# Turning 12 of the 48 banks of cached keys beside the third tile of the recurrence

## What was changed

The transposes of slices 0, 1 and 2 of round 0 (12 banks) move from behind the recurrence to 12 points between the third tile's steps, one bank at each, in ring `W`; the first is the fourth point (`LATE_POINT`). ScalarE's copies of these banks into `KTS` move with them. Behind the recurrence `sample_scores(0)` now stands ahead of `fm_sums`, and slices 3 to 11 follow in their old order. VectorE's `latent_queries` moves from a point late in the third tile (`k == 11`) to its first (`k == 0`), and ScalarE waits for it before it writes slice 2.

```diff
@@ -152,6 +152,7 @@
 OD_ORDER = [7, 8, 9, 6, 2, 3, 0, 1, 4, 5]
 
 HEAD_POINTS = 3
+LATE_POINT, EARLY_KEYS = 3, 3
 ACT_TILES = (KD, 6)
 
 
@@ -721,7 +722,19 @@
                             ins = pe.matmul(b[32 * j:32 * j + 32, NB * g:NB * g + NB], QLP[0:96, 4 * g + j, k, :], C8T[0:96, k, :], start=(k == 0), stop=(k == 2))
                 close(V, ins, "scur")
 
-            points = itertools.count()
+            def keys_turned(n, j, ring):
+
+                u, k = n // 3, n % 3
+                sm, half = 4 * (u // 2) + j, u % 2
+                if k == 0:
+                    pe.wait_ge(ev(f"cache_kv_in{sm}_{half}"), 16 * 4)
+                    pe.wait_ge(ev(f"cache_krope_in{sm}_{half}"), 16 * 4)
+                b = ring.claim()
+                for i in range(4):
+                    ins = pe.transpose(b[0:96, P * i:P * i + P], CK[sm, 4 * half + i][:, 96 * k:96 * k + 96], ident)
+                close(ring, ins, f"kt{n}")
+
+            points, late = itertools.count(), itertools.count()
 
             def beside(tt, k=None, b=None):
 
@@ -734,6 +747,9 @@
                     if part_ == 1 and 0 < h <= MH:
                         attend(h - 1)
                 elif tt == 2:
+                    n, j = divmod(next(late) - LATE_POINT, 4)
+                    if 0 <= n < EARLY_KEYS:
+                        keys_turned(n, j, W)
                     if k == 12:
                         new_scores()
                 elif k == 0:
@@ -928,19 +944,10 @@
 
             pe.wait_ge(w_free, W.n)
 
-            def keys_turned(n):
-
-                u, k = n // 3, n % 3
-                g, half = u // 2, u % 2
+            def keys_of(n):
+
                 for j in range(4):
-                    sm = 4 * g + j
-                    if k == 0:
-                        pe.wait_ge(ev(f"cache_kv_in{sm}_{half}"), 16 * 4)
-                        pe.wait_ge(ev(f"cache_krope_in{sm}_{half}"), 16 * 4)
-                    b = A.claim()
-                    for i in range(4):
-                        ins = pe.transpose(b[0:96, P * i:P * i + P], CK[sm, 4 * half + i][:, 96 * k:96 * k + 96], ident)
-                    close(A, ins, f"kt{n}")
+                    keys_turned(n, j, A)
 
             def sample_scores(u):
 
@@ -980,21 +987,17 @@
                             ins = pe.matmul(b[f, 0:KVL], P8[:, g, pg, f], CK[4 * g + j, pg][:, 0:KVL], start=False, stop=(pg == NPG - 1))
                 close(V, ins, f"o8{g}")
 
-            keys_turned(0)
-            keys_turned(1)
+            sample_scores(0)
             fm_sums(OSQ1, cst("blk"), 4, False, "hn_var1", "hn_sq", A)
-            keys_turned(2)
-            keys_turned(3)
-            sample_scores(0)
-            for n in (4, 5, 6):
-                keys_turned(n)
+            for n in (3, 4, 5, 6):
+                keys_of(n)
             sample_scores(1)
             for n in (7, 8, 9):
-                keys_turned(n)
+                keys_of(n)
             sample_probs(0)
             sample_scores(2)
-            keys_turned(10)
-            keys_turned(11)
+            keys_of(10)
+            keys_of(11)
             sample_scores(3)
             sample_values(0)
             sample_probs(1)
@@ -1165,7 +1168,7 @@
                     if part_ == 2 and h < MH:
                         normalised(h)
                 elif tt == 2:
-                    if k == 11:
+                    if k == 0:
                         latent_queries()
                     if k == 12:
                         new_scores()
@@ -1429,7 +1432,11 @@
                     if part_ == 1 and 0 < h <= MH:
                         attend(h - 1)
                 elif tt == 2:
-                    pass
+                    n, j = divmod(next(late) - LATE_POINT, 4)
+                    if 0 <= n < EARLY_KEYS:
+                        if n == 2:
+                            act.wait_ge(ev("qlp_ready"), 1)
+                        plain(KTS[n][0:96, j, :], 512, 96)
                 elif k == 0:
                     sample_rows(0)
                 elif k == 1:
@@ -1505,10 +1512,8 @@
                 for part_, at in ((SCS[g], 2), (SCUR[:, g, :], 3)):
                     act.activation(part_, part_, ACT.Exp, bias=STS[:, g, 0:1], accum_out=STS[:, g, at:at + 1]).then_inc(ev("ps_exp"), 1)
 
-            keys_turned(0)
-            keys_turned(1)
             std(OSD1, WD, 64e-5, 4)
-            for n in range(2, 9):
+            for n in range(3, 9):
                 keys_turned(n)
             sample_exps(0)
             for n in range(9, 12):
```

## The program it belongs to

```python
def wkv7(r, w, k, v, a, b, S0):              # the recurrence, over 272 prompt positions
    def step(S, inp):
        r_t, w_t, k_t, v_t, a_t, b_t = inp
        sa = jnp.einsum('bhij,bhj->bhi', S, a_t)
        S = S * w_t[:, :, None, :] + sa[..., None] * b_t[:, :, None, :] + v_t[..., None] * k_t[:, :, None, :]
        return S, jnp.einsum('bhij,bhj->bhi', S, r_t)
...
past_c = cache_kv[page_table, i].reshape(nb, -1, KV_LORA)
past_kr = cache_krope[page_table, i].reshape(nb, -1, QK_ROPE)
...
s = jnp.einsum('bqhc,bkc->bhqk', q_lat, c) + jnp.einsum('bqhr,bkr->bhqk', q_rope, kr)
pr = jax.nn.softmax(mask(s * MLA_SCALE), axis=-1)
o_lat = jnp.einsum('bhqk,bkc->bqhc', pr, c)
```

## Baseline

| | |
|---|---|
| time, median of 3 runs | 901.03 us (898.85 to 916.48) |
| the profiled execution's own time | 902.26 us |
| its span in the profile | 900.6 us |
| mean granted TensorE clock | 0.968 |
| TensorE busy with matmuls (PE) | 848.7 us, 94% |
| VectorE (DVE) / ScalarE (ACT) busy | 439.1 us / 241.9 us |
| chain that ended last | PE 72%, DVE 13%, DMA 6%, ACT 4% |

### One profiled run, no edit

The page is one execution under the profiler, slowest core; times in us unless marked ns, Lnnn a source line. Parts: engine busy times, 40 slices in busy tenths (PEclk is TensorE's granted clock), DMA queues, the critical chain, the costliest instruction groups (busy, mean ns, idle before and its releaser), DMA issues.

```text
span 900.6 us, 20960 instructions
## 1 busy us (share of the span) xinstructions
PE 848.7 (94%) x8756; PEld 611.1 (68%) x8756; DVE 439.1 (49%) x946; ACT 241.9 (27%) x520; POOL 165.9 (18%) x217
## 2 busy tenths in 40 slices
PE   9799999999999999999989898989999999899996
PEld 6688777777656666787765576668766776556664
DVE  3599954747223425244851744533644373233436
ACT  1035222124111112235533422230660062111113
POOL 6006024000500001000008954002700005000000
PEclk9999989998999999999999999995899999999999
DMA  9773801145999999342100040002726367999911
GB/s 261 246 227 66 194 13 47 58 171 208 381 416 418 416 405 253 106 129 54 46 7 16 17 151 17 4 1 75 228 66 233 140 237 278 417 415 418 414 46 49
DMA packets 79836, 165.27 MB, mean 184 GB/s; under 512 B 19809, under 2 KB 58136, under 8 KB 70850
## 3 DMA queue, kind: packets, MB, share of 16 engines
q1 hardware_dynamic: 68348, 149.43, 46.2%
q0 software_dynamic: 6624, 14.06, 5.3%
q10 hardware_dynamic: 4768, 0.41, 0.5%
HBM read 155.70 MB, written 6.99 MB: 181 GB/s over the span
## 4 chain that ended last, share of the span: by engine, by line
PE 72%; DVE 13%; DMA 6%; ACT 4%; issue 2%; ACTq 2%; SPq 1%; DVEq 0%
PE bank L2147 11%; PE bank L1711 11%; PE bank L2014 7%; PE bank L2194 6%; PE bank L2182 6%; DMA scratch<-in_moe_w_up 3%; DVE scratch L2269 3%; PE bank L835 3%; PE bank L1673 2%; DMA scratch<-in_s_c_re 2%; ACTq L2724 2%; PE bank L942 2%; SPq L2966 1%; PE bank L685 1%; DVE scratch L2266 1%
## 5 line engine op out<-in xcount | busy, mean ns | idle before, releaser
L2728 ACT ACTIVATE scratch<-bank 128x280 f32<-128x280 f32 (+6 forms) x125 | 57.7, 474 | 394.6 <-PE bank L2182 101.7
L1711 PE MATMUL bank<-x_fm,weight_slots 128*128 128x280 f32 x576 | 139.5, 403 | 1.7 <-ACT scratch L2728 0.8
L1711 PEld LDWEIGHTS bank<-x_fm,weight_slots 128*128 128x128 f32 x576 | 109.2, 191 | 30.0 <-ACT x_fm L2826 1.8
L2147 PE MATMUL bank<-weight_slots,scratch 128*64 128x256 f32 x672 | 93.6, 380 | 0.8 <-DVE scratch L2266 0.4
L2269 DVE TENSOR_TENSOR scratch<-bank,scratch 128x256 f32<-128x256 f32 x16 | 6.8, 424 | 156.1 <-PE bank L2147 156.1
L2147 PEld LDWEIGHTS bank<-weight_slots,scratch 128*64 128x64 f32 x672 | 59.4, 137 | 24.8 <-issue 5.2
L2194 PE MATMUL bank<-scratch 128*128 128x280 f32 x256 | 66.6, 406 | 0.0
L2014 PE MATMUL bank<-scratch,weight_slots 128*128 128x280 f32 x256 | 62.5, 402 | 0.0
L1673 PE MATMUL bank<-warm 128*128 128x256 f32 x196 | 56.9, 424 | 4.1 <-ACTq L1402 2.4
L2147 PE MATMUL bank<-scratch 128*64 128x256 f32 x352 | 57.0, 379 | 3.4 <-DMA scratch<-in_moe_w_up 3.4
L2269 DVE TENSOR_TENSOR scratch<-scratch 128x128 f32<-128x128 f32 (+13 forms) x74 | 50.8, 698 | 18.5 <-ACT scratch L2728 16.4
(11 more groups left out here) (452 smaller groups left out, 1276.2 us busy)
## 6 DMA issues: line engine op xcount, KB each, us to landing
weight_slots<-in_moe_w_down SPq DMA_DIRECT2D x24, 1024.0 KB, 13.8
weight_slots<-in_moe_w_up SPq DMA_DIRECT2D x22, 1024.0 KB, 12.3
weight_slots<-in_moe_w_gate SPq DMA_DIRECT2D x20, 1024.0 KB, 15.0
scratch<-in_moe_w_gate SPq DMA_DIRECT2D x12, 1024.0 KB, 11.2
scratch<-in_moe_w_up SPq DMA_DIRECT2D x10, 1024.0 KB, 12.7
weight_slots<-in_od_w_in SPq DMA_DIRECT2D x9, 1024.0 KB, 6.1
weight_slots<-in_ev_w_in SPq DMA_DIRECT2D x8, 1024.0 KB, 11.2
scratch<-in_moe_w_down SPq DMA_DIRECT2D x8, 1024.0 KB, 15.9
```

Source lines behind the costliest of these rows:

```text
L1711: ins = pe.matmul(b[:, 0:NT], w[:, k, P * m2:P * m2 + P], src[:, k, :], start=(k == 0), stop=(k == kt - 1))
L2147: ins = pe.matmul(b[CAP * j:CAP * j + CAP, 0:DE], XG[:, q % 2, k, CAP * j:CAP * j + CAP], w[j][:, k, :], start=(k == 0), stop=(k == KD - 1))
L2728: return act.activation(dst, b[:rows, 0:width], f, **kw).then_inc(ring.free, 1)
```

## Timing with the edit

Slower: a run takes 1.6% more time than it did.

| | before | after |
|---|---|---|
| time, median of 10 runs each | 902.14 us | 915.71 us |
| ratio to before | | 1.0158, 95% interval 1.0111 to 1.0205 |
| span of the profiled execution | 900.6 us | 919.5 us |
| mean granted TensorE clock | 0.968 | 0.953 |
| TensorE busy (PE) | 848.7 us | 864.1 us |

The kernel became slower, by 0.0158 x 902 = 14.3 us (10.0 to 18.5). Three marks divide the profiles around the change: the third tile's first row transposes, the end of its last state product, and the output projection's first product. The first fence is the timeline of the kernel before (start, duration, engine, line, operation), the second that of the kernel after.

A forecast was written before the change was run, and what follows sets the result against it. Where the change acts, the prediction took a chain of small TensorE and VectorE steps, then the turning of the keys, as the bound. Added banks paid by the clock, 3.5 us gained behind the tile: 901.0 - 3.5 = 897.5 us, range 891 to 905.

The forecast's parts named there:

- The gain behind the tile: Behind the third tile 12 banks are missing: the second scores could start 4.7 us earlier, of which 3.5 us is kept.
- The step that failed is the clock: In the third tile, dense 128-column passes bring the clock back for part of it; some 7 us becomes 3.5 us.
- What the banks add: On TensorE in the third tile: 5.5 us at full clock or 11 us at half, about 2 us swallowed by waits.
- the case I held to be the less likely one: Third tile: the clock stays low through all 12 banks, and the tile grows by some 9 us.
- the 3.5 us I kept: Behind the third tile: the part of the 4.7 us gain expected to arrive despite the last cached pages.
- the rival I named: Clock low through all 12 banks: tile and last pages 9 us later, later gain covers half, kernel takes 906 us.

## Afterwards

### Why the prediction was wrong

The forecast was a gain of 3.5 us (897.5 us, 891 to 905); measured was a loss of 14.3 us (10.0 to 18.5). Outright: the change moved 12 banks of transposes onto a TensorE that was itself the bound of the third tile and ran at half clock, and this lengthened the tile by 10.3 us. The gain behind the tile was lost because the last cached pages, which are issued from the tile's end on, did not come sooner after it, but 2.5 us later.

- The step that failed is the clock. I took it as likeliest that dense transposes between the small steps would bring the clock back for part of the tile, so that the added work would be paid for. It stayed at 0.50 from about 615 to 652 us, through all 12 banks, and rose only at the end of eight averaging matmuls of 280 columns. The Trainium skill (TensorE: Matmul & The Clock Gate, Part 4: PE-mode transpose) says that full clock does not engage for transposes. This case agrees in that 12 banks in 20 us did not raise the clock; but a clock once full was kept at 1.00, through 64 transposes in 7.34 us behind the tile.
- That half clock about doubles the price of a bank was right, and shown: with unread dense matmuls in the tile's opening the clock held at 1.00, the four transposes of a bank took 0.57 us and not 1.02 us, and the tile from its first small steps on fell from 32.0 to 23.9 us. But the clock would not have paid for the banks, as I took it to. Without banks, at half clock, this stretch was 21.7 us, so that even at full clock they added 2.2 us: 12 banks of 0.57 us are 6.9 us, and the steps of 16 columns hardly run faster at full clock (0.49 us and not 0.54 us). That kernel took 1.0070 of the time before (1.0029 to 1.0111), as its opening took 4.5 us more too.
- What the banks add was sized about right for the case I held to be the less likely one: 9 us at half clock, with some 2 us swallowed by TensorE's waits of 0.44 us. Measured: 12 banks of 1.02 us lengthened the tile by 10.3 us, so 1.9 us were swallowed. With a quarter of each bank's transposes, and everything else as it was, the tile went back from 37.2 to 29.7 us and the time to a ratio of 1.0021 (0.9982 to 1.0060).
- The gain behind the tile was right as work, and wrong as time. I put it at 4.7 us, of which 3.5 would be kept in spite of the wait for the last pages. With that wait taken out (the 12 banks turned from pages already there), the stretch from the tile's end to the output projection was 57.1 us, 4.6 us below the 61.7 us of before; with the wait it was 62.7 us. Before, the last page landed 26.0 + 2.4 = 28.4 us after the tile's end, and the bank that needs it began 32.0 us after it: about 3.5 us to win. That this equals the 3.5 us I kept is luck, as I worked out neither moment. In the changed kernel the page was issued after the same 26.0 us but landed only 4.9 us later, at 30.9 us, and about 1 us of the room was left. Beside it ran a weight load that was now issued 0.3 us ahead of the page and no longer 0.6 us behind; that this load slowed the page is likely, and not shown by a run of its own.
- The wait did more than cancel the gain. TensorE stood idle for 5.2 us, the clock fell (to 0.50 at about 676 us), and the six unread matmuls and the eight transposes behind it took 4.7 us together and not 2.6 us. So the rival I named, 906 us if the clock stays low through all 12 banks, was too low as well: it let the later gain cover half of the loss.
- The later order is innocent: with the banks put back behind the tile and all else of the change kept, the kernel took 1.0033 (0.9976 to 1.0090) of the time before.

The two stretches explain 11.3 us, inside the measured 10.0 to 18.5 us. The rest of the profiled difference, 6.3 us ahead of the tile and 1.3 us behind the output projection, was not traced to the change.

### What to carry to other kernels

"TensorE is waiting between small steps" has to be counted in microseconds per step: here 0.44 us in every 2.08 us, some 2 us in all, which is two banks of 1.02 us at this clock and not 12. Work moved ahead pays only if what then ends last comes sooner too: subtract the landing of the last load from the moment it is used, and that is the most there is to win. Then ask which other transfers the earlier work lets start beside that load; here its landing went from 2.4 to 4.9 us. If the stretch into which work is moved lies at half clock, price the work at half clock, and do not count on it to bring the clock back.

### What the runs showed of the hardware

- A run of 16 matmuls of 16x16 (fp32) took 0.54 us from start to start at half clock, in the changed kernel, and 0.49 us at full clock, with unread dense matmuls in the tile's opening; four transposes of 128 columns took 1.02 and 0.57 us, and 16 matmuls of 16x64 1.82 and 0.99 us. So the clock matters for the wide ones and hardly for those of 16 columns, and a chain of such steps gains little from it.
- The clock does not do the same in every execution. With the same opening of unread matmuls it held at 1.00 through all 12 banks in one profile, and fell in the second bank in another.
- After an idle gap of 5.2 us on TensorE, in the changed kernel, the clock was at 0.50 where it had been at 1.00, and six unread matmuls took 2.77 us and not 1.46 us. With a quarter of each early bank's transposes the gap was 4.6 us and they took 2.76 us. So these waits cost more than their own length.
- The last page (16 KB) landed 2.0 and 2.4 us after its issue in the two kernels in which the next weight load was issued at least 0.6 us behind it, and 4.0 to 4.9 us after it in the five in which that load came ahead of it or within 0.1 us.
